# A hybrid diffusion step on one core: modulation by columns in the expert norms, the rows of h finished on GpSimd, a router in column groups

## The chip, the cores and the metric

The kernel runs on one core of a Trainium2 chip. The metric is the device time of one execution in microseconds (us). Three runs of the kernel before took 1223.38, 1224.53 and 1227.70 us; the median is 1224.53 us. The execution that the profiler recorded took 1224.34 us.

## The reference, cut to what matters

The step takes 128 context tokens and 256 latent tokens (384 together, model width 1024) through two trunk layers. Layer 0 mixes tokens by neighbourhood attention and by Hyena long convolutions, layer 1 by a gated recurrence in two directions. Each layer ends with a mixture of experts (MoE):

```python
h = rmsnorm(x, norm_g[l, 1]) * (1 + sc2) + sh2     # sc2, sh2: one row of 1024 per kind of token
scores = sigmoid(h @ router_w)                     # 16 experts in 4 groups
sel = scores + router_b
group_score = top_k(sel by group, 2).sum(-1)
best = argmax(group_score)                         # one group of 4 experts
idx = top_k(where(in_group, sel, -inf), 2)         # two experts of that group
gates = scores at idx / their sum
act = silu(h @ w_gate[e]) * (h @ w_up[e]) * gates
x = x + g2 * (act @ w_down[e])
```

The modulation rows (shift, scale and gate of each half layer) come from a product of the condition vectors with `ada_w`. All numbers are float32. The weights of the 16 experts of a layer are 48 transfers of 2 MB.

## The kernel before, in words

The program is written by hand for five engines: each has its own instruction stream, runs it in order, and waits on semaphores. Tokens lie in three chunks of 128 rows (chunk 0: context, chunks 1 and 2: latent). The parts of one MoE stage, in the order in which they run, with the lines of the kernel before:

- **Norm.** ScalarE takes the sum of squares and the root of a chunk (`sumsq`, L1018 and L1020). VectorE inverts the root and makes `h` in rows, the modulation included, in two operations over 128x1024 a chunk (`norm`, L1345 and L1347). TensorE transposes the chunk (`transposes`, L612), and ScalarE and VectorE copy one half each to `hT` (`transposed`, L1039 and L1354).
- **Router.** TensorE multiplies `hT` with the 16 router columns, eight products a chunk (`router`, L497), ScalarE takes the sigmoid (L1048), VectorE selects the two experts of each token in some forty small steps (`router`, L1395 to L1428). The stage of matmuls named `keep_clock` (L588) computes nothing that is used.
- **Positions.** TensorE counts, by products with a triangle and with ones, which place each token has at its expert (in `moe`, L497), VectorE turns this into counts and places (L1438 to L1450), signals `pos_ready`, and, after a branch on the largest count, makes the selection matrices `place` (L1496 and L1499).
- **Gather.** TensorE gathers the rows of `h` by products with `place` into a buffer ordered by expert, six units of 12 matmuls (`gather`, L698).
- **Experts.** For each expert two products for gate and up (L717), SiLU on ScalarE (L1092), a product on VectorE (L1527), a transposition (L732) and the down product (L749). An expert with more than 64 tokens does each product twice. GpSimd stores the results and gathers them back by token (L463 to L473).

SyncE issues the expert weights (L316, L318, L323). They lie in two buffers for gate, up and down each, in the memory that the mixers use too, so the first transfer waits until the last `x` of the mixer is written (L1376). After five transfers the sixth waits until TensorE has used the gate weights of the first expert.

A product in float32 stands in the trace as two matmul instructions, a transposition as one. The other norm of each layer already has its modulation by columns: the rows are only divided by the root (`scaled`, L1336), and the transposed copies, four a half chunk, multiply and add one column of scale and shift (L1042 and L1358).

## Time and profile before

| | us |
|---|---|
| median of three runs | 1224.53 |
| profiled execution | 1224.34 |
| its span, first to last instruction | 1222.7 |
| VectorE makes the last rows of h, layer 0 (ends) | 393.1 |
| first gather matmul, layer 0 | 425.15 |
| first gather matmul, layer 1 | 927.35 |

The profile gives a busy share of 86% for TensorE's matmuls, 29% for VectorE, 19% for ScalarE and 10% for GpSimd, a mean granted TensorE clock of 0.928 of full speed, and 263 GB/s over the DMA queues. A row of the timeline merges like instructions that follow each other; "PEld" is TensorE's weight load, which runs beside its matmuls, and "SPq" is SyncE's sequencer issuing a transfer. Times are from the start of the span. Lines named L... are those of the kernel before unless the text says otherwise.

### The profile page before, as it was taken

How to read it: one execution, taken by the hardware profiler on the slowest of the kernel's cores; microseconds unless marked ns; L12 is line 12 of the kernel's file. 1: busy time of each engine (PE TensorE's matmuls, PEld its weight loads, DVE VectorE, ACT ScalarE, POOL GpSimd, SP SyncE). 2: the span in 40 equal slices, each digit the busy share in tenths (PEclk: the TensorE clock that was granted, in tenths of full speed). 3: DMA queues.
4: the chain of work that ended last, by engine and by line, in shares of the span. 5: the costliest groups of instructions: out<-in, count | busy, mean ns of one | idle time of the engine just before them, and what ended most of it. 6: DMA issues, size and time to landing. Idle time of an engine off the chain costs nothing.

```text
span 1222.7 us, 14613 instructions
## 1 busy us (share of the span) xinstructions
PE 1057.3 (86%) x5446; PEld 580.7 (47%) x5447; DVE 356.1 (29%) x741; ACT 230.9 (19%) x430; POOL 117.8 (10%) x188
## 2 busy tenths in 40 slices
PE   4898999978998899998889639996988998999780
PEld 1233555425454676554445325553465664555440
DVE  3522310363836610000000064378254000000004
ACT  1230110100412011111001051793110111001012
POOL 5003320003000100001000240000000001001002
PEclk9899999988999699999889969998978999999995
DMA  8789592247573548999999962211080999999974
GB/s 307 271 314 252 196 326 82 87 147 279 210 260 135 213 181 323 357 409 413 413 413 414 353 250 77 69 69 69 0 344 11 405 402 410 413 373 398 414 306 163
DMA packets 118424, 321.73 MB, mean 263 GB/s; under 512 B 8680, under 2 KB 9769, under 8 KB 111642
## 3 DMA queue, kind: packets, MB, share of 16 engines
q1 hardware_dynamic: 105584, 286.32, 61.4%
q0 software_dynamic: 10016, 32.64, 8.0%
q10 hardware_dynamic: 2762, 1.92, 0.6%
q8 instruction: 42, 0.69, 0.2%
q14 instruction: 20, 0.16, 0.0%
HBM read 304.50 MB, written 16.36 MB: 262 GB/s over the span
## 4 chain that ended last, share of the span: by engine, by line
PE 63%; DMA 14%; DVE 8%; SPq 5%; ACT 4%; issue 3%; DVEq 2%; POOL 0%; ACTq 0%; POOLq 0%
PE ps L497 21%; PE ps L717 18%; PE ps L749 7%; PE ps L628 7%; DMA W<-in_moe_w_up 7%; PE ps L698 6%; SPq L318 2%; DMA W<-in_a_in_w 2%; PE ps L527 2%; SPq L323 2%; DMA W<-in_ada_w 1%; DMA mods<-in_hy_d 1%; PE ps L514 1%; DMA mods<-in_ada_w 1%; DMA W<-y_rows,row_i 1%
## 5 line engine op out<-in xcount | busy, mean ns | idle before, releaser
L497 PE MATMUL ps<-hT,W 128*128 128x384 f32 (+1 forms) x596 | 201.9, 498 | 5.3 <-ACT hT L1042 3.4
L717 PE MATMUL ps<-W,hT 128*64 128x256 f32 x1280 | 149.1, 394 | 18.6 <-DMA W<-in_moe_w_up 18.5
L497 PEld LDWEIGHTS ps<-hT,W 128*128 128x128 f32 x596 | 113.8, 193 | 92.9 <-issue 12.4
L717 PE MATMUL ps<-W,mods 128*64 128x256 f32 x1152 | 134.9, 395 | 14.5 <-DMA W<-in_moe_w_up 10.9
L749 PE MATMUL ps<-W,mods 128*64 128x512 f32 x608 | 136.3, 593 | 2.6 <-ACT mods L1102 2.6
L1527 DVE TENSOR_TENSOR mods<-mods,ps 128x256 f32<-128x256 f32 x38 | 15.5, 420 | 401.0 <-ACT mods L1092 401.0
L717 PEld LDWEIGHTS ps<-W,hT 128*64 128x64 f32 x1280 | 94.5, 142 | 69.1 <-issue 28.2
L717 PEld LDWEIGHTS ps<-W,mods 128*64 128x64 f32 x1152 | 85.1, 143 | 60.6 <-issue 24.0
L628 PE MATMUL ps<-W,hT 128*128 128x512 f32 x192 | 86.0, 605 | 10.3 <-DVE hT L1757 9.2
L467 POOL DMA_DIRECT2D y_rows<-hT x52 | 27.3, 525 | 613.2 <-ACT hT L1123 610.9
L749 PEld LDWEIGHTS ps<-W,mods 128*64 128x64 f32 x608 | 43.1, 137 | 77.0 <-issue 73.5
L698 PE MATMUL ps<-E,h 128*128 128x256 f32 x288 | 68.2, 397 | 4.3 <-DVE E L1499 4.3
L698 PEld LDWEIGHTS ps<-E,h 128*128 128x128 f32 x288 | 56.2, 198 | 17.2 <-DVE E L1499 6.1
L628 PEld LDWEIGHTS ps<-W,hT 128*128 128x128 f32 x192 | 36.5, 193 | 58.2 <-issue 56.7
L1092 ACT ACTIVATE mods<-ps 128x256 f32<-128x256 f32 x32 | 12.2, 382 | 183.4 <-PE ps L717 183.4
L497 PE MATMUL ps<-h,W 128*128 128x512 f32 (+2 forms) x120 | 38.6, 483 | 7.6 <-DVE h L1305 6.1
L588 PE MATMUL ps<-const 128*128 128x512 f32 x70 | 39.9, 728 | 2.8 <-ACT hT L1123 1.2
L497 PE MATMUL ps<-W 64*128 64x128 f32 (+5 forms) x180 | 36.5, 400 | 4.0 <-DVE W L1620 4.0
L497 PEld LDWEIGHTS ps<-W 64*128 64x128 f32 (+2 forms) x180 | 25.7, 206 | 21.4 <-issue 11.2
L1123 ACT ACTIVATE hT<-ps 128x512 f32<-128x512 f32 x32 | 19.1, 596 | 80.5 <-PE ps L749 80.5
L527 PE MATMUL ps<-mods,scT 128*2 128x512 f32 x192 | 26.0, 622 | 8.7 <-DMA mods<-in_ada_w 8.4
L612 PE MATMUL ps<-const,h 128*128 128x128 f32 x72 | 12.6, 339 | 24.1 <-DVE h L1336 21.1
(270 smaller groups left out, 929.6 us busy)
## 6 DMA issues: line engine op xcount, KB each, us to landing
W<-in_moe_w_gate SPq DMA_DIRECT2D x32, 2048.0 KB, 12.3
W<-in_moe_w_up SPq DMA_DIRECT2D x32, 2048.0 KB, 14.4
W<-in_moe_w_down SPq DMA_DIRECT2D x32, 2048.0 KB, 16.0
mods<-in_ada_w SPq DMA_DIRECT2D x30, 1024.0 KB, 4.9
W<-in_ada_w SPq DMA_DIRECT2D x18, 1024.0 KB, 8.6
W<-in_a_in_w SPq DMA_DIRECT2D x6, 2048.0 KB, 14.2
mods<-mod_rows POOLq DMA_DIRECT2D x4, 2048.0 KB, 12.0
W<-in_c_in_w SPq DMA_DIRECT2D x4, 2048.0 KB, 12.6
```

The source lines that it names most:

```text
L318: sp.dma_start(wu[b], wu_d[e]).then_inc(gu_ld[b], 16)
L323: sp.dma_start(wd[b], wd_d[e]).then_inc(dn_ld[b], 16)
L467: pool.dma_start(dst[0, a, :, 0:1, :], y_h[64 * a:64 * a + 64, b, 0:1]).then_inc(q[f"y_st{b}"], 16)
L497: last = nc.tensor.matmul(out, a, b, start=(i == 0), stop=(i == len(pairs) - 1))
L527: last = nc.tensor.matmul(ps[32 * j:32 * j + 2, 7 - b % 2, :], lhs, ada_w1[p % 2][:, j * 512:(j + 1) * 512], start=(k == 0), stop=(k == KD ...
L588: nc.tensor.matmul(ps[:, bank, :], ident, const[:, 0:512], start=True, stop=True)
L628: m_ = nc.tensor.matmul(ps[:, t, :], catT[:, k, c * P:(c + 1) * P], wout[:, k, half * 512:(half + 1) * 512], start=first and k == ks[0], s ...
L698: last = nc.tensor.matmul(ps[:, bank, col:col + 2 * P], h[:, c, P * (4 * (u % 2) + k):P * (4 * (u % 2) + k) + P], place[:, u // 2 % 2, c, ...
L717: last = nc.tensor.matmul(ps[64 * fh:64 * fh + 64, B_GU[r], col:col + 256], tok[:, k // 4, k % 4, :], w[:, k, 256 * fh:256 * fh + 256], st ...
L749: last = nc.tensor.matmul(ps[64 * dh:64 * dh + 64, B_DN[r], :], actT_h[:, r, k % 2, 64 * (k // 2):64 * (k // 2) + 64], wd[b][:, k, 512 * d ...
L1123: A(y_h[:, b, 0, :], ps[:, B_DN[0], :], ACT.Copy).then_inc(q["y_ev"], 1)
L1527: return V.tensor_tensor(act_h[:, r, :], silu_h[:, r, :], ps[:, B_GU[r], 256:512], ALU.mult)
```

## The change

Seven edits, all in the MoE stages of both layers:

1. The expert norm divides rows by the root only (`scaled`), and the modulation is applied in the copies after the transposition, by columns. These columns come from `mod_rows` in memory: GpSimd loads 16 rows of 128 for each kind of token (`column_rows`), TensorE transposes them, and VectorE copies them to `modC` (`columns`).
2. The gather still reads modulated rows: GpSimd multiplies `h` by the scale row and adds the shift row in place, after the transposition of each chunk (`h_rows`), and the first gather waits for all three chunks.
3. The router product is done in four column groups of the array, with the 16 router columns padded to 32 as the weights and 256 or 128 tokens as the moving side. Each group holds the sum over two of the eight slices of the model width; a copy on ScalarE and one product with stacked identities (`fold4`) add the four.
4. Eight operations of the selection become two, one copy goes, and the signal to TensorE comes before the gates are made.
5. Nine products for the positions become four over 64 columns, on a buffer with zeros at both sides. The steps after them are rearranged, and `place` of the first unit is made before the branch.
6. Table loads of ScalarE move forward: a 1-column activation with Sqrt, Sigmoid or SiLU stands before the place where each is needed. `ada_rows(1, 2)` moves from ahead of the router of layer 0 to the experts.
7. The third gather unit moves behind the gate and up products of the second expert, right ahead of the fourth.

The semaphores of the branch for more than 128 tokens an expert, which isn't taken here, are renamed; that is left out below.

TensorE in layer 0, from the transposition to the position product. In these rows `const` with `h` is a transposition, `rw` the router columns, `const` alone `keep_clock`. The kernel before:

```order
L612 MATMUL ps<-const,h 128x128 [waits norm_h]
L612 MATMUL ps<-const,h 128x128 x7
L497 MATMUL ps<-rw,hT 128x16 [waits tr_dve,tr_act,rw_ld]
L497 MATMUL ps<-rw,hT 128x16 x7
L612 MATMUL ps<-const,h 128x128 [waits norm_h]
L612 MATMUL ps<-const,h 128x128 x7
L497 MATMUL ps<-rw,hT 128x16 [waits tr_dve,tr_act,rw_ld]
L497 MATMUL ps<-rw,hT 128x16 x7
L497 MATMUL ps<-rw,hT 128x16 [waits tr_dve,tr_act,rw_ld]
L497 MATMUL ps<-rw,hT 128x16 x7
```

The same place in the changed kernel:

```order
L665 MATMUL ps<-const,h 128x128 [waits norm_h]
L665 MATMUL ps<-const,h 128x128 x7
L665 MATMUL ps<-const,h 128x128 [waits norm_h]
L665 MATMUL ps<-const,h 128x128 x7
L637 MATMUL ps<-hT,rw 32x256 [waits tr_act,tr_dve,rt_pad,rw_ld]
L637 MATMUL ps<-hT,rw 32x256 x7
L637 MATMUL ps<-hT,rw 32x128 [waits tr_act,tr_dve,rt_pad,rw_ld]
L637 MATMUL ps<-hT,rw 32x128 x7
L646 MATMUL ps<-const,E 128x16 [waits rt_part]
L646 MATMUL ps<-const,E 128x16 x2
```

The transposition of the last chunk no longer stands behind a router product of the first, the router has 16 products of 32 output rows in place of 24 of 128, and three fold products follow that wait for ScalarE's copy.

GpSimd in layer 0, between the loads for the second layer's modulation (`c<-in_norm_g`) and the expert loop (`counts`). The kernel before:

```order
L395 DMA c<-in_norm_g 1x16x32 x4
L401 DMA mod_rows<-c 3x1x512 x8
L453 TENSOR_LOAD counts
L453 COMPARE_AND_BRANCH
L454 UNCONDITIONAL_BRANCH
```

The same place in the changed kernel:

```order
L409 DMA c<-in_norm_g 1x16x32 x4
L432 TENSOR_TENSOR h<-h,mods 128x1024
L434 TENSOR_TENSOR h<-h,mods 128x1024
L432 TENSOR_TENSOR h<-h,mods 128x1024
L434 TENSOR_TENSOR h<-h,mods 128x1024
L432 TENSOR_TENSOR h<-h,mods 128x1024
L434 TENSOR_TENSOR h<-h,mods 128x1024
L415 DMA mod_rows<-c 3x1x512 x8
L424 DMA rows_m<-mod_rows 16x128 x4
L491 TENSOR_LOAD counts
```

Six operations over 128x1024 and four small loads stand ahead of the expert loop of GpSimd.

TensorE at the first two experts of layer 0, without the rows of the second half of an expert (`E,h` is a gather, `W` the gate and up products). The kernel before:

```order
L717 MATMUL ps<-W,mods 64x256 x32
L698 MATMUL ps<-E,h 128x256 [waits pc_ev_l0,p_ready_l0]
L698 MATMUL ps<-E,h 128x256 x11
L735 COMPARE_AND_BRANCH [waits tr_ev_l0,act_ready_l0]
L732 MATMUL ps<-const,mods 128x128 x2
L717 MATMUL ps<-W,hT 64x256 x32
L698 MATMUL ps<-E,h 128x256 [waits pc_ev_l0,p_ready_l0]
L698 MATMUL ps<-E,h 128x256 x11
```

The same place in the changed kernel:

```order
L771 MATMUL ps<-W,mods 64x256 x32
L789 COMPARE_AND_BRANCH [waits tr_ev_l0,act_ready_l0]
L786 MATMUL ps<-const,mods 128x128 x2
L771 MATMUL ps<-W,hT 64x256 x32
L752 MATMUL ps<-E,h 128x256 [waits pc_ev_l0,p_ready_l0]
L752 MATMUL ps<-E,h 128x256 x11
L752 MATMUL ps<-E,h 128x256 [waits pc_ev_l0,p_ready_l0]
L752 MATMUL ps<-E,h 128x256 x11
```

The transposition of the first expert's activations follows its gate and up products directly, and two gathers follow each other.

The core of the diff:

```diff
+        def mod_col(i, v_, k, c):
+            if i == 0:
+                return modT[:, v_, k, c:c + 1]
+            at = (0, 0, 32, 48)[i] + (16 if i == 1 else 32) * c + 8 * v_ + k
+            return modC[:, at:at + 1]
...
+            def column_rows(l):
+                pool.wait_ge(s["mod_st"], 128 * (l + 1))
+                for c in range(2):
+                    for g, v_ in enumerate((3,) if l == 0 else (0, 3)):
+                        r = 16 * c if l == 0 else 32 * c + 16 * g
+                        pool.dma_start(rows_m[r:r + 16, :], mod_d[l, c, v_ * D:(v_ + 2) * D].rearrange("(r p) -> r p", p=P)).then_inc(s["col_ld"], 16)
+
+            def h_rows(i):
+                pool.wait_ge(s["mod_dma"], 32 * ((i + 1) // 2))
+                for c in range(TC):
+                    m = min(c, 1)
+                    pool.wait_ge(s["tr_mm"], 6 * i + 2 * c + 2)
+                    gp.tensor_tensor(h[:, c, :], h[:, c, :], mods[:, m, 4, :], ALU.mult)
+                    pool.drain()
+                    gp.tensor_tensor(h[:, c, :], h[:, c, :], mods[:, m, 3, :], ALU.add).then_inc(s["h_rows"], 1)
...
-            def router(i, c):
+            def router(i, c0_, c1_):
                 pe.wait_ge(s["rw_ld"], 32)
-                pe.wait_ge(s["tr_act"], 3 * i + c + 1)
-                pe.wait_ge(s["tr_dve"], 3 * i + c + 1)
-                last = mm(ps[:, c, 0:NE], [(hT[:, k, c * P:(c + 1) * P], rw[:, k, :]) for k in range(KD)])
-                if c == TC - 1:
+                pe.wait_ge(s["rt_pad"], 1)
+                pe.wait_ge(s["tr_act"], 3 * i + c1_)
+                pe.wait_ge(s["tr_dve"], 3 * i + c1_)
+                for k in range(2):
+                    for j in range(4):
+                        last = nc.tensor.matmul(ps[32 * j:32 * j + 32, 6, c0_ * P:c1_ * P], rw[:, 2 * j + k, :],
+                                                hT[:, 2 * j + k, c0_ * P:c1_ * P], start=(k == 0), stop=(k == 1))
+                if c1_ == TC:
                     last.then_inc(s["rt_mm"], 1)
 
+            def router_fold(i):
+                pe.wait_ge(s["rt_part"], (i + 1) // 2)
+                for c in range(TC):
+                    last = nc.tensor.matmul(ps[:, c, 0:NE], rt_part[:, c * P:(c + 1) * P], fold4, start=True, stop=True)
+                last.then_inc(s["rt_mm"], 1)
...
             def transposes(i):
-                if i == 1:
-                    pe.wait_ge(s["ada_row"], 5)
-                    keep_clock(5, 6)
-                    mod_transposes(mrow1, 6)
-                elif i:
-                    keep_clock(5, 7)
+                if i:
+                    if i < 3:
+                        pe.wait_ge(s["modt_ev"], 2)
+                    keep_clock(3 if i % 2 else 5, 7 if i == 3 else 6)
...
             def moe(l):
-                pe.wait_ge(s["ada_row"], 6)
-                keep_clock(7, 7)
+                keep_clock(7, 5)
                 pe.wait_ge(s["rt_sig"], l + 1)
                 pe.wait_ge(s["rt_gates"], l + 1)
-                for c in range(TC):
-                    mm(ps[:, c, 0:NE], [(ones, R["t1"][:, a, :]) for a in range(c)] + [(tri, R["t1"][:, c, :])])
-                mm(ps[:, 3, 0:NE], [(ones, R["t1"][:, a, :]) for a in range(TC)]).then_inc(s["pos_mm"], 1)
-                keep_clock(3, 7)
+                mm(ps[:, 3, 0:64], [(ones, t1pad[:, 32:96]), (ones, t1pad[:, 16:80]), (ones, t1pad[:, 0:64]),
+                                    (tri, t1pad[:, 48:112])]).then_inc(s["pos_mm"], 1)
+                keep_clock(3, 5)
                 pe.wait_ge(s["pos_ready"], l + 1)
...
                     def gather(u):
+                        if u == 0:
+                            pe.wait_ge(s["h_rows"], 3 * (l + 1))
...
                     gather(0)
                     gather(1)
                     gate_up(0, 0, count(0))
-                    gather(2)
-                    body(0, gathers=(3, 4))
-                    body(1, gathers=(5,))
+                    body(0, gathers=((2, 3), (4,)))
+                    body(1, gathers=((5,),))
...
             def sumsq(i, given=None, base=0):
+                if i:
+                    A(small[:, 40 + i:41 + i], eps_c, ACT.Sqrt)
...
+                if i % 2:
+                    A(small[:, 32 + i:33 + i], eps_c, ACT.Sigmoid)
...
-                    if i % 2:
-                        A(hT[:, 0:4, c * P:(c + 1) * P], ps[:, bank[2 * c], :].rearrange("p (k t) -> p k t", k=4), ACT.Copy).then_inc(s["tr_act"], 1)
-                    else:
...
+                    for k in range(4):
+                        last = A(hT[:, k, c * P:(c + 1) * P], ps[:, bank[2 * c], k * P:(k + 1) * P], ACT.Identity,
+                                 bias=mod_col(i, 0, k, min(c, 1)), scale=mod_col(i, 1, k, min(c, 1)))
+                    last.then_inc(s["tr_act"], 1)
 
             def moe(l):
-                act.wait_ge(s["rt_mm"], l + 1)
+                act.wait_ge(s["rt_mm"], 2 * l + 1)
+                A(rt_part, ps[:, 6, 0:T], ACT.Copy).then_inc(s["rt_part"], 1)
+                act.wait_ge(s["rt_mm"], 2 * l + 2)
                 A(R["sc"], ps[:, 0:TC, 0:NE], ACT.Sigmoid).then_inc(s["rt_sig"], 1)
+                A(small[:, 48 + l:49 + l], eps_c, ACT.Silu)
...
+            def columns(l):
+                n = 32 * (l + 1)
+                v.wait_ge(s["modt_mm"], l + 2)
+                V.tensor_copy(modC[:, 32 * l:32 * l + n], ps[:, 6 + l, 0:n]).then_inc(s["modt_ev"], 1)
...
             def router(l):
+                V.memset(t1pad[:, 0:48], 0.0)
...
+                V.tensor_copy(slot2[:, 0:P], slot_row)
+                V.tensor_scalar(slot2[:, P:2 * P], slot_row, float(P), None, ALU.add)
...
-                for o in range(EPG):
-                    V.tensor_tensor(m4[:, :, :, o], g4[:, :, :, o], gin, ALU.mult)
-                v.drain()
-                for o in range(EPG):
-                    V.tensor_tensor(m4[:, :, :, o], m4[:, :, :, o], geq, ALU.add)
-                v.drain()
...
+                V.tensor_tensor(mf, gf, gin_o, ALU.mult)
+                v.drain()
+                V.tensor_tensor(mf, mf, geq_o, ALU.add)
+                v.drain()
...
-                V.tensor_copy(R["w"], R["t1"])
-                v.drain()
-                V.tensor_tensor(R["t1"], R["t1"], R["t2"], ALU.add)
+                V.tensor_tensor(R["t1"], R["w"], R["t2"], ALU.add).then_inc(s["rt_gates"], 1)
...
+                V.tensor_tensor_scan(off_b[:, 1:17], ones[:, 0:NE], total_n, 0.0, ALU.mult, ALU.add)
+                V.tensor_reduce(cnt_f, total_n[0:1], AX.X, ALU.max)
+                V.tensor_copy(counts[:, 0:NE], total_n[0:1])
+                v.drain()
+                V.tensor_tensor(pos_s, pos_c, off_b[:, None, 0:NE].broadcast_to([P, TC, NE]), ALU.add)
+                V.tensor_copy(counts[:, NE:2 * NE], off_b[0:1, 0:NE])
+                V.tensor_copy(counts[:, 2 * NE:2 * NE + 1], cnt_f)
+                V.tensor_tensor(posm, R["t1"], pos_c, ALU.mult)
+                v.drain().then_inc(s["pos_ready"], 1)
+                V.tensor_tensor(slot_t, hots, pos_s[:, None, :, :].broadcast_to([P, 2, TC, NE]), ALU.mult)
+                v.drain()
+                V.tensor_reduce(slot_j[0], slot_t, AX.X, ALU.add)
...
+                places(0)
...
             gated(0)
-            norm(1, 3)
+            scaled(1, h)
             transposed(1)
-            ada_rows(1, 2, mrow1, mrow1, gt1)
-            mod_columns(1, 6)
-            moe(0)
+            moe(0, lambda: ada_rows(1, 2, mrow1, mrow1, gt1))
+            columns(1)
```

## Rows read from the trace of the kernel before

**Rows 1.** Chain of waits: start us, us, what held it.

```profile
561.86 4.49 SPq L318
```

**Rows 2.** Timeline, issues of expert weights: start us, us, engine, line, operation, [idle before].

```profile
395.50 4.86 SPq L323 DMA_DIRECT2D W<-in_moe_w_down  x1
...
442.89 0.37 SPq L316 DMA_DIRECT2D W<-in_moe_w_gate  x1
...
945.13 0.37 SPq L316 DMA_DIRECT2D W<-in_moe_w_gate  x1
```

**Rows 3.** Stretch: us, busy us of PE, PEld, DVE, ACT, POOL, PEclk, DMA share, GB/s.

```profile
416.00:419.00 3.00, 3.00 (x13) 2.85 (x14) 0.36 (x3) 0.00 (x0) 0.00 (x0) 0.50 0.00 0
```

**Rows 4.** Timeline of layer 0, norm and router products.

```profile
386.16 0.29 ACT L1020 ACTIVATE small<-small 128x1 f32<-128x1 f32 x1
...
391.91 1.23 DVE L1347 TENSOR_TENSOR h<-h,mods 128x1024 f32<-128x1024 f32 x1
...
399.74 6.13 PE L497 MATMUL ps<-rw,hT 128*128 128x16 f32 x28
...
406.15 0.21 DVE L1395 TENSOR_TENSOR E<-E,rbias 128x48 f32<-128x48 f32 x1 [1.54 <-ACT E L1048]
```

**Rows 5.** Timeline of layer 0, selection to first gather.

```profile
409.26 0.42 DVE L1409 TENSOR_TENSOR E<-E 128x12 f32<-128x12 f32 x4 [0.43 <-issue]
...
413.61 0.21 DVE L1420 TENSOR_TENSOR E<-E 128x48 f32<-128x48 f32 x1
...
415.05 3.47 PE L497 MATMUL ps<-E,const 128*128 128x16 f32 x18 [1.56 <-DVE gates L1428]
...
418.56 0.20 DVE L1438 TENSOR_TENSOR E<-E,ps 128x48 f32<-128x48 f32 x1 [3.66 <-PE ps L497]
...
423.80 1.29 DVE L1499 SCALAR_TENSOR_TENSOR E<-E 128x256 f32<-128x256 f32 x3
...
425.15 12.31 PE L698 MATMUL ps<-E,h 128*128 128x256 f32 x48 [1.94 <-DVE E L1499]
```

**Rows 6.** Timeline, keep_clock of both layers, then layer 1's last root and first gather.

```profile
405.71 7.78 PE L588 MATMUL ps<-const 128*128 128x512 f32 x14
...
418.37 4.85 PE L588 MATMUL ps<-const 128*128 128x512 f32 x6
...
908.19 9.12 PE L588 MATMUL ps<-const 128*128 128x512 f32 x14
...
888.90 0.29 ACT L1020 ACTIVATE small<-small 128x1 f32<-128x1 f32 x1
...
927.35 12.31 PE L698 MATMUL ps<-E,h 128*128 128x256 f32 x48 [2.33 <-DVE E L1499]
```

**Rows 7.** VectorE groups by shape: count, busy us, mean ns.

```profile
L1336 DVE TENSOR_SCALAR h<-x,small 128x1024 f32<-128x1024 f32 x3 | 2.3, 753 | 0.2
```

**Rows 8.** Timeline, 12 modulated copies on ScalarE in layer 1.

```profile
720.90 4.55 ACT L1042 ACTIVATE hT<-ps,modT 128x128 f32<-128x128 f32 x12 [0.63 <-PE ps L612]
```

**Rows 9.** Chain of waits: products in four column groups.

```profile
125.41 1.83 PE ps L514 x16
```

**Rows 10.** Timeline, VectorE beside GpSimd near the start, and GpSimd's two-input operations.

```profile
10.49 0.35 DVE L1282 TENSOR_SCALAR mods<-mods 64x384 f32<-64x384 f32 x1
...
17.03 0.95 POOL L413 MEMSET c<- 64x1024 f32 x1
...
17.28 0.91 DVE L1282 TENSOR_SCALAR mods<-mods 64x384 f32<-64x384 f32 x1
...
147.99 8.76 POOL L437 TENSOR_TENSOR E<-E,const 128x448 f32<-128x448 f32 x8
```

**Rows 11.** Timeline of layer 0, the first expert.

```profile
439.02 7.13 PE L717 MATMUL ps<-W,mods 128*64 128x256 f32 x64 [1.56 <-issue]
...
446.49 1.28 ACT L1092 ACT_TABLE_LOAD   x1 [7.97 <-PE ps L717]
...
448.20 0.42 DVE L1527 TENSOR_TENSOR mods<-mods,ps 128x256 f32<-128x256 f32 x1 [5.55 <-ACT mods L1092]
```

More of the change, by code:

```diff
@@ L764, in body @@
                             if b < len(gathers):
-                                gather(gathers[b])
+                                for u in gathers[b]:
+                                    gather(u)
                             down(i, b, n[b])
@@ L1448, in moe, with places @@
-                V.tensor_copy(cnt_f[:, NE:2 * NE], off_a[0:1, :])
-                v.drain()
-                V.tensor_copy(counts[:, :], cnt_f)
-                v.drain().then_inc(s["pos_ready"], 1)
+                def places(j):
+                    if j > 1:
+                        v.wait_ge(q["pc_mm"], 2 * j - 2)
+                    for c in range(TC):
+                        V.tensor_scalar(place[:, j % 2, c, :], slot2, slot_j[j][:, 0, c:c + 1], None, ALU.is_equal)
+                    v.drain()
+                    for c in range(TC):
+                        last = V.scalar_tensor_tensor(place[:, j % 2, c, :], slot2, slot_j[j][:, 1, c:c + 1],
+                                                      place[:, j % 2, c, :], ALU.is_equal, ALU.add)
+                    last.then_inc(q["p_ready"], 1)
@@ L1490, in count @@
                         return v.value_load(counts[0:1, bass.ds(e, 1)])
-                    def places(j):
-                        if j > 1:
-                            v.wait_ge(q["pc_mm"], 2 * j - 2)
-                        for c in range(TC):
-                            V.tensor_scalar(place[:, j % 2, c, :], slot2, slot_j[j][:, 0, c:c + 1], None, ALU.is_equal)
-                        v.drain()
-                        for c in range(TC):
-                            last = V.scalar_tensor_tensor(place[:, j % 2, c, :], slot2, slot_j[j][:, 1, c:c + 1],
-                                                          place[:, j % 2, c, :], ALU.is_equal, ALU.add)
-                        last.then_inc(q["p_ready"], 1)
                     def staged(e, b):
```

213 lines of the change are left out of this document (105 added, 108 removed).

## The prediction

> **What bounds the kernel now.** I read the chain of waits first, then SyncE's issues, then the timeline of the stage between a mixer and its experts, in both layers. In the chain the reader is to see that layer 0 lies on TensorE from its first gather at 425.15 until 561.86, where it passes to the issues of expert weights [rows 1, 5]. In SyncE's timeline the fifth transfer goes out at 395.50 and the sixth only at 442.89, in layer 1 at 945.13 [rows 2]: the sixth waits for the first gate product, some 18 us behind the first gather. From 416 to 419 the DMA engines move nothing [rows 3], so the stream is idle for at least 442.9 - 416 = 27 us. If the first gather starts X earlier, gate product, stream and experts all start X earlier, up to X = 27 us. So I work out the new start of the first gather, layer by layer, and add what is lost behind it.
>
> The starting point is the last root of the norm: it ends at 386.16 + 0.29 = 386.45 in layer 0 [rows 4] and at 889.19 in layer 1 [rows 6]. The first gather follows 38.7 us later in layer 0 and 38.2 us later in layer 1. Nothing ahead of the root moves on the path, but for one transposition of 32 columns between two output products of layer 0, for which I take 0.2 us.
>
> **The change part by part, layer 0.**
>
> Norm, copies and router. Before, VectorE ends its rows at 393.14, the router products end at 405.87, and the selection starts at 406.15 [rows 4]. Three divisions by the root at 0.75 us [rows 7] replace six operations, and end near 387.6; the modulated copies on ScalarE then set the pace. Behind the root stand a table load of 1.28 [rows 11], a one-column activation of 0.29 and twelve copies in 4.55 [rows 8]: 386.45 + 6.12 = 392.6. VectorE's half lies beside it. The last router products are 16 instructions of 128 columns in four groups; 16 of 512 columns took 1.83 [rows 9], so the bounds are a quarter of that, 0.5, and 16 x 0.219 = 3.5 at the spacing of the old products [rows 4]. I take 1.3, near the lower, since these use the groups. ScalarE's copy over 384 columns lies between one and three copies of rows 8 (0.38 to 1.14); I take 0.6. The fold is six instructions at 0.219, 1.3; the sigmoid 0.3; four handovers 0.3. The selection starts at 392.6 + 3.8 = 396.4, 9.75 us earlier. The table loads that go from the path are in this sum.
>
> Selection. Before it takes 406.15 to 415.05 [rows 4, 5]. The signal now follows the step at 413.61, which ends at 413.82, with 0.14 for the handover: 7.8 us. Two groups of four steps at 0.42 each become two steps of 0.21 [rows 5], -0.4; a copy with its drain goes, -0.26. New: 7.1 us.
>
> Positions. 18 instructions took 3.47, 0.193 each [rows 5]; eight take 1.55 at 1.2 GHz and about half of that at 2.4 GHz.
>
> Places. From 418.56 to the gather at 425.15 VectorE took 6.6 us [rows 5]. Now about ten small steps in four rounds (1.9, at the 0.2 to 0.3 us of such a step), three comparisons (0.95) and the last three at 1.29 [rows 5] stand there, and the branch comes later: 4.15 us.
>
> TensorE's own queue. keep_clock stands ahead of the position products: 14 instructions, 7.78 us in layer 0 and 9.12 in layer 1 [rows 6]. Started near 396.0 it ends between 403.8 and 405.1, about 1 us later than 396.4 + 7.1 = 403.5. Behind the positions, six more and the branch must be through before the gather: 4.85 us at 1.2 GHz [rows 6], and about 1 us for the branch (under 1.94, TensorE's idle time ahead of the old gather [rows 5]).
>
> GpSimd's six operations. This decides the forecast. Eight operations with two inputs over 448 columns took 8.76, 1.095 each [rows 10]; by columns that is 2.5 us for 1024, so six take 15.0. They may start when the first chunk is transposed and VectorE has done its last division, near 387.5, and end near 403. The gather comes later, so their own length is hidden. What they do to VectorE is not: its selection falls from 396.4 on into the same time. The trace shows once that the two engines shut each other out: VectorE's step of 0.35 took 0.91 when it started 0.25 after a GpSimd memset, and ended 0.2 behind it [rows 10]. No row shows a two-input VectorE step beside a GpSimd operation that reads. The bounds are no effect, and a halt of every such step until the running GpSimd operation ends. I take the second, since rows 10 is the only row of both engines on one memory at once where the step was fit to collide. By it VectorE gets in one or two steps between two GpSimd operations; these end at 403.7, and 6.6 of the 7.1 us of selection are still to do: 410.3. The Trainium skill, page "SBUF — State Buffer", section "Who interferes with whom", says that a VectorE instruction with both inputs in SBUF contends with a GpSimd instruction that reads SBUF, and that the loser stands still for the whole instruction of the other. By that rule the time is the forecast below; without it, the first rival. No run here shows the case itself.
>
> TensorE then idles from 404.5 to 410.3. After an idle time of 1.56 us before, its position products took 0.193 each and the granted clock of the stretch behind it was 0.50, the 1.2 GHz level [rows 3, 5]; I take that level. Positions end at 410.3 + 0.1 + 1.55 = 411.95, keep_clock at 416.8, the branch at 417.8; VectorE is ready at 416.1. First gather: 417.8 in place of 425.15, X = 7.35.
>
> Layer 1. The same distance from the root, 31.35 us, gives 889.19 + 31.35 = 920.55 in place of 927.35 [rows 6], X = 6.8.
>
> Behind the first gather. The transposition of the first expert's activations follows its gate product at once, and must wait for SiLU and VectorE: the old product ends at 446.15, VectorE's step at 448.62 [rows 11]; without the table load of 1.28 that leaves 1.2 us, which a gather covered. The fourth gather now follows the third into the same banks and waits for its copy; the wait of that kind ahead of the first gate product was 1.56 [rows 11]. The two come to between 0 (if the earlier release of the second expert's weights gives it back) and 2.8 a layer; I take 2.2, since TensorE holds the chain there. `ada_rows(1, 2)` lies beside the second expert's products, GpSimd's stores and column loads ahead of its first result store, due some 20 us later. `columns(1)` adds 0.2 ahead of the next norm.
>
> **The sum.** 7.35 + 6.8 - 2 x 2.2 - 0.2 - 0.2 = 9.35 us. Against the profiled execution (1224.34, span 1222.7 and 1.6 around it; the median of the runs is 1224.53, 0.2 more) this gives 1215.0 us.
>
> **The rivals.**
> Free ports: VectorE and GpSimd don't disturb each other here. Then TensorE sets the positions at 404.5; they take 1.1, the places 4.15: first gather at 409.8, X = 15.4, in layer 1 by the same distance 14.9. Less the same 4.8: 25.5 us, 1198.8 us. For it: small steps use little of a port. Against it: rows 10.
>
> No gain: the clock eats it. The first two gathers took 12.31 us for 48 instructions, some of them at 1.2 GHz [rows 5]; if TensorE idles longer ahead of them and they run at that level to the end, they take some 9 us more. In one layer that takes the 9.35 away: 1224, with a range of 1220 to 1228 us. Against it: keep_clock stands ahead of them as before.
>
> Slower: GpSimd's rows come last. The gather waits for them, so from (422.7 - 387.5) / 6 = 5.9 us an operation on, the layer is no faster than before. At 7 us, were each halted by VectorE as often as it halts VectorE, they end at 429.5, and both layers lose 4.4 + 2.2: 1238 us. Against it: 1.095 us for 448 columns.
>
> That the expert stream would not follow the gather is against rows 2 and 3; I count it with the no-gain case.
>
> **How the numbers follow.** The forecast has a chance of 0.55, with a range of its own of 1208 to 1220; free ports 0.34 (1196 to 1203); no gain 0.08; slower 0.03. I give 1215 with a range of 1197 to 1220, which leaves out a small part of the free-ports case and the last two. A measurement of this kernel tells about 0.3%, 3.7 us, from no change. Faster by more than that takes the first two and a little of the third: 0.92; within it 0.05; slower 0.03.
>
> **What the profile after would show.** The selection starting near 396.4 and 899 supports the first part; a start later than 399 would make column groups or copies dearer. VectorE's small steps stretched to 1 to 2.5 us while GpSimd's six operations run, and ending right behind them, support the halt; steps of 0.2 us throughout refute it, and the first gather then starts near 410 and 913. The sixth transfer must move with the first gather by the same amount. The forecast is wrong if GpSimd's operations are far from 2.5 us, or if the third and fourth gather wait for more than 3 us.

## The result and the profile after

The changed kernel takes 1235.97 us (median of four runs, 1235.37 to 1239.47) against 1224.64 for the kernel before (1223.38 to 1227.7): a ratio of 1.0097, 95% interval 1.0080 to 1.0113. It is 11.3 us slower, where 9.35 us faster was forecast, and lies outside the range of 1197 to 1220. The profiled execution took 1239.47 us with a span of 1237.8, the slowest of the four, so the differences of the table below add up to 15.1 us. Lines named L... in rows of a later kernel are that kernel's own.

The table cuts both spans at the same events, read from the timelines. "Last x" is the end of VectorE's last addition into x ahead of a MoE (128x1024, 1.23 us), "first down" the first down product of expert 0.

| stretch, us | before | after | difference |
|---|---|---|---|
| start to last x, layer 0 | 384.92 | 390.44 | +5.52 |
| to the first gather | 40.23 | 34.81 | -5.42 |
| to the first down | 45.87 | 49.13 | +3.26 |
| to last x, layer 1 | 416.63 | 425.06 | +8.43 |
| to the first gather | 39.70 | 33.99 | -5.71 |
| to the first down | 38.98 | 40.66 | +1.68 |
| to the end | 256.37 | 263.71 | +7.34 |

So the change does gain at both first gathers, and loses a little behind them. Of the 3.26 us in layer 0, 1.7 belong to the clock: from 448 to 450 us the granted clock was 0.50, the 1.2 GHz level, and the second expert's gate and up products took 15.72 us in place of 14.03. TensorE had waited 1.51 us before that; a run below with the same wait kept 1.00 there, so the wait alone does not explain it. The 21 us that turn the sign are in the three stretches that the change hardly touches: the start, and the two expert streams.

A stretch in the middle of layer 0's experts, where the weights bound both kernels: us, busy us of each engine, PEclk, DMA share, GB/s. Before:

```profile
600.00:620.00 20.00, 16.67 (x122) 9.29 (x120) 0.85 (x2) 1.36 (x3) 1.04 (x2) 0.91 1.04 412
```

After, the same stretch, and four microseconds ahead of the first gather:

```profile
421.00:425.00 4.00, 3.46 (x5) 1.01 (x3) 3.71 (x14) 0.00 (x0) 0.00 (x0) 0.64 0.02 6
600.00:620.00 20.00, 12.80 (x84) 6.62 (x82) 0.85 (x2) 2.34 (x5) 2.09 (x4) 0.91 1.04 397
```

The DMA share, 1.04, says that the 16 engines are full both times, but they move 397 GB/s in place of 412: the same transfers take 3.8% longer. Ahead of the gather the stream still stands still, as in [rows 3].

SyncE's timeline after, the rows that answer to [rows 2], and the place of the chain of waits that answers to [rows 1]:

```profile
401.40 5.15 SPq L337 DMA_DIRECT2D W<-in_moe_w_down  x1
441.28 0.37 SPq L330 DMA_DIRECT2D W<-in_moe_w_gate  x1
...
949.54 0.37 SPq L330 DMA_DIRECT2D W<-in_moe_w_gate  x1
```

```profile
565.11 7.38 SPq L332
```

Counted from the last x, the sixth transfer goes out 50.8 us behind it in layer 0, where [rows 2] has 58.0, and 50.1 in layer 1 where it was 57.5. That is 7.1 and 7.4 us earlier: it followed the gather, and gained some 1.7 us more because the first two gathers took 10.60 us (layer 0) and 10.78 (layer 1) in place of 12.31. The chain passes from TensorE to the transfers at 565.11, 174.7 us behind the last x; the 561.86 of [rows 1] is 176.9 behind it. So at the hand-over 2.3 us of the gain are still there. From there on the transfers set the pace, at the lower rate.

GpSimd's timeline after, layer 0:

```profile
392.65 2.72 POOL L432 TENSOR_TENSOR h<-h,mods 128x1024 f32<-128x1024 f32 x1 [101.83 <-PE ps L665]
401.76 2.44 POOL L434 TENSOR_TENSOR h<-h,mods 128x1024 f32<-128x1024 f32 x1 [6.38 <-issue]
404.16 2.34 POOL L432 TENSOR_TENSOR h<-h,mods 128x1024 f32<-128x1024 f32 x1
...
411.42 2.36 POOL L434 TENSOR_TENSOR h<-h,mods 128x1024 f32<-128x1024 f32 x1
```

The steps take 2.34 to 2.72 us, against 2.5 forecast. But the second starts 6.38 us behind the end of the first, with no releaser in the profile (`issue`), so the six end at 413.78, 23.3 us behind the last x (the forecast had 18.8). VectorE's selection beside them:

```profile
401.07 0.21 DVE L1453 TENSOR_TENSOR E<-E,rbias 128x48 f32<-128x48 f32 x1 [3.73 <-ACT E L1108]
...
402.60 1.63 DVE L1434 TENSOR_TENSOR E<-E 128x12 f32<-128x12 f32 x1
404.30 2.23 DVE L1436 TENSOR_TENSOR E<-E,const 128x12 f32<-128x12 f32 x1
406.60 0.17 DVE L1438 TENSOR_REDUCE E<-E 128x3 f32<-128x12 f32 x1
406.84 2.17 DVE L1440 TENSOR_TENSOR E<-E 128x12 f32<-128x12 f32 x1
409.08 2.22 DVE L1463 TENSOR_SCALAR E<-E 128x12 f32<-128x12 f32 x1
411.38 0.21 DVE L1468 TENSOR_TENSOR E<-E 128x48 f32<-128x48 f32 x1
411.66 2.19 DVE L1470 TENSOR_TENSOR E<-E 128x48 f32<-128x48 f32 x1
...
417.36 0.21 DVE L1476 TENSOR_TENSOR E<-E 128x48 f32<-128x48 f32 x1
```

A step of 12 columns takes up to 2.23 us and ends with the GpSimd step beside it; the reduction between keeps its 0.17. From the end of GpSimd's work on each step takes 0.2. TensorE behind the selection, the rows that answer to [rows 5]:

```profile
417.72 1.94 PE L536 MATMUL ps<-E,const 128*128 128x64 f32 x8 [10.82 <-DVE E L1476]
419.45 5.01 PE L627 MATMUL ps<-const 128*128 128x512 f32 x6
425.25 10.60 PE L752 MATMUL ps<-E,h 128*128 128x256 f32 x48 [0.80 <-issue]
```

### The profile page after: what moved, and what is told of

It is laid out like the page before. It is cut to its first block, busy times and chain, and to the rows that moved or that the text cites. A ratio compares the mean times of both kernels' runs of the same rounds, so it can differ in the third digit from the quotient of the medians.

```text
span 1237.8 us, 14527 instructions
## 1 busy us (share of the span) xinstructions
PE 1033.7 (84%) x5396; PEld 556.4 (45%) x5397; DVE 367.4 (30%) x739; ACT 238.6 (19%) x458; POOL 149.7 (12%) x207
## 4 chain that ended last, share of the span: by engine, by line
PE 60%; DMA 16%; DVE 8%; SPq 6%; ACT 5%; issue 3%; DVEq 2%; POOL 0%; ACTq 0%; POOLq 0%
PE ps L536 18%; PE ps L771 17%; DMA W<-in_moe_w_up 7%; PE ps L682 7%; PE ps L803 7%; PE ps L752 5%; DMA mods<-in_ada_w 4%; SPq L332 3%; SPq L337 2%; DMA W<-in_a_in_w 2%; PE ps L566 2%; DMA mods<-in_hy_d 1%; ACT hT L1100 1%; PE ps L553 1%; SPq L330 1%
## 5 line engine op out<-in xcount | busy, mean ns | idle before, releaser
L771 PE MATMUL ps<-W,hT 128*64 128x256 f32 x1280 | 153.6, 403 | 26.2 <-DMA W<-in_moe_w_up 25.7
L682 PE MATMUL ps<-W,hT 128*128 128x512 f32 x192 | 85.9, 604 | 10.3 <-DVE hT L1810 9.2
L752 PE MATMUL ps<-E,h 128*128 128x256 f32 x288 | 64.9, 383 | 3.7 <-ACT mods L1138 2.4
L432 POOL TENSOR_TENSOR h<-h,mods 128x1024 f32<-128x1024 f32 x6 | 14.5, 2412 | 261.0 <-PE ps L665 261.0
L627 PE MATMUL ps<-const 128*128 128x512 f32 x62 | 32.9, 682 | 1.6 <-DVE W L1420 0.8
```

Source lines behind the costliest of these rows:

```text
L627: nc.tensor.matmul(ps[:, bank, :], ident, const[:, 0:512], start=True, stop=True)
L682: m_ = nc.tensor.matmul(ps[:, t, :], catT[:, k, c * P:(c + 1) * P], wout[:, k, half * 512:(half + 1) * 512], start=first and k == ks[0], s ...
L752: last = nc.tensor.matmul(ps[:, bank, col:col + 2 * P], h[:, c, P * (4 * (u % 2) + k):P * (4 * (u % 2) + k) + P], place[:, u // 2 % 2, c, ...
L771: last = nc.tensor.matmul(ps[64 * fh:64 * fh + 64, B_GU[r], col:col + 256], tok[:, k // 4, k % 4, :], w[:, k, 256 * fh:256 * fh + 256], st ...
```

## Why the transfers are slower: where their destination starts

In both programs the buffers of a partition lie one behind the other: const, rbias, x, h, hT, mods, W. The change lengthens const by 16 columns for `fold4`, 64 bytes, so everything behind it starts 64 bytes higher. In the kernel before, x, mods and W start at a multiple of 512 bytes; after, 64 bytes beyond one. Four runs move the starts and no instruction.

The first gives the old kernel the new starts.

```diff
         rbias = sb("rbias", NE)[:, :]
+        sb("pad", 16)
         x = sb("x", TC * D)[:, :].rearrange("p (c d) -> p c d", c=TC)
```

> The kernel before with one unused buffer of 64 bytes a partition ahead of x, so that x, h, mods and W start 64 bytes higher in each partition (at 64 instead of 0 beyond a multiple of 512), as they do in the changed kernel, whose constants are 64 bytes longer; nothing else differs. Theory 1 (the start of the destination in the partition sets the rate of the weight transfers): the rate in the saturated stretch of layer 0's experts falls from 413 GB/s to about 397, the start-up and both expert streams get longer by what they got longer in the changed kernel (about 5.5 us, 7 to 8 us and 7 us), and the time is 1240 to 1248 us against 1224.6. Rival (the lower rate belongs to the chip or the day, or to something else in the change): the rate stays at 413 and the time within 0.3% of 1224.6.

1245.42 us against 1225.23: 1.0171, interval 1.0145 to 1.0197. The same stretch:

```profile
600.00:620.00 20.00, 16.84 (x116) 9.04 (x112) 0.85 (x2) 1.32 (x3) 1.04 (x2) 0.83 1.04 395
```

The old instructions with buffers 64 bytes higher move 395 GB/s. In the cuts of the table its two gathers and first downs stay within 0.45 us of before; the last x comes 10.3 us later, and the two streams take 6.8 and 7.3 us more.

The second gives the new kernel the old starts: scT and modC, 448 bytes, are allocated ahead of x.

```diff
         rbias = sb("rbias", NE)[:, :]
+        scT = sb("scT", 16)
+        modC = sb("modC", 96)
         x = sb("x", TC * D)[:, :].rearrange("p (c d) -> p c d", c=TC)
...
-        scT = sb("scT", 16)
...
-        modC = sb("modC", 96)
```

> The changed kernel with its two small buffers scT and modC (448 bytes a partition) allocated ahead of x, so that x, h, mods and W start at a multiple of 512 bytes again, as in the kernel before; no instruction differs. Theory 1 (destination start sets the rate): the rate goes back to about 413 GB/s and the time falls from 1236 to about 1218 us (1216 to 1221): the gain that its trace shows at the first gather, 5.4 and 5.7 us, less about 3.3 and 1.7 us behind it. Rival: 1236 us with 397 GB/s.

1221.06 us, ratio 0.9966 (0.9948 to 0.9984): now faster than before, though less than expected.

```profile
600.00:620.00 20.00, 15.23 (x100) 7.78 (x98) 1.27 (x3) 1.75 (x4) 1.04 (x2) 0.91 1.04 412
```

The rate is back. Theory 1 stands in both directions: 64 bytes of placement cost the old kernel 20.2 us and the new one 14.9 (1235.97 - 1221.06). Two more runs ask which boundary counts; `gates` (192 bytes) or scT alone (64) goes ahead of x.

> The changed kernel with its buffer of gates (192 bytes a partition) allocated ahead of x, so that x, h, mods and W start 256 bytes beyond a multiple of 512; no instruction differs. If a start at a multiple of 256 is enough for the higher rate: 413 GB/s in the saturated stretch and about 1221 us. If it takes a multiple of 512: 397 GB/s and about 1236 us.

> The changed kernel with its buffer scT (64 bytes a partition) allocated ahead of x, so that x, h, mods and W start 128 bytes beyond a multiple of 512; no instruction differs. If a start at a multiple of 128 is enough for the higher rate: 413 GB/s and about 1221 us. If it takes 256 or more: about 397 GB/s and 1236 us; a rate between the two would say that the cost goes by the number of bytes beyond the boundary.

At 256 beyond a multiple of 512 the time is 1220.35 us (0.9966, 0.9950 to 0.9983), at 128 it is 1236.06 (1.0098, 1.0079 to 1.0116). The stretch at 256:

```profile
600.00:620.00 20.00, 18.24 (x136) 9.73 (x134) 1.27 (x3) 1.75 (x4) 1.05 (x2) 0.97 1.04 412
```

and at 128:

```profile
600.00:620.00 20.00, 17.47 (x104) 9.15 (x102) 0.85 (x2) 1.36 (x3) 1.04 (x2) 0.78 1.04 398
```

A start at a multiple of 256 is enough here, one at 128 is not, and 64 and 128 cost the same. The single packets of SyncE's queue in layer 0's experts show what the price goes by. They are rows of 2048 bytes (gate and up) and of 4096 (down), and their median time in the traces is:

| start beyond a multiple of 512, bytes | 2048 bytes, ns | 4096 bytes, ns |
|---|---|---|
| 0 (before, and the changed kernel put right) | 84 | 159 |
| 256 | 84 | 159 |
| 64 (the old kernel, and the new one) | 88 | 164 |
| 128 | 88 | 164 |

So a row pays some 4 to 5 ns more whatever its length and whatever the offset, and longer rows lose a smaller share. The Trainium skill, page "DMA: Bandwidth & Descriptors", section "How a descriptor splits into AXI transactions", says of a descriptor that does not begin at a 256-byte boundary that its first transaction starts at the boundary below it, and that the bytes ahead of it are fetched and still cost beats; it speaks of reading, and these runs move the side that is written. The boundary agrees with these runs. The amount does not: counted in the page's beats, a row of 2048 bytes would take 66 in place of 64 at 64 (an estimate, 3% more) and 68 at 128 (6%), and the packets show 5% at both.

In this stretch nearly all that moves is weights into W, so the loss here is W's. Elsewhere it is not the same 4%: from 100 to 113 us, where transfers into W and mods run beside small loads of GpSimd, the rate is 290 GB/s before, 294 in the changed kernel put right, and 247 and 250 at 64 bytes, with the engines full each time. Why the loss is larger there, and how it divides among the moved buffers, was not tried.

## What GpSimd's rows cost

All further kernels have the buffers at a multiple of 512 bytes, and are compared with the 1221.06 us of that run. The runs come from three sessions, in which the kernel before took 1225.23, 1224.43 and 1223.69 us, so a difference across sessions is uncertain by one or two us.

First the price of the rows: the six steps are left out, and the experts gather rows without modulation.

```diff
-                    gp.tensor_tensor(h[:, c, :], h[:, c, :], mods[:, m, 4, :], ALU.mult)
-                    pool.drain()
-                    gp.tensor_tensor(h[:, c, :], h[:, c, :], mods[:, m, 3, :], ALU.add).then_inc(s["h_rows"], 1)
+                    pool.sem_inc(s["h_rows"], 1)
```

> The changed kernel with x, h, mods and W at a multiple of 512 bytes, and without GpSimd's six row steps in both layers: the rows that the experts gather stay unmodulated, that part of the computation is left out. Theory of the prediction (VectorE's steps with two inputs in SBUF stand still while a GpSimd step runs): without them the selection ends about 9 us earlier in each layer, the first gather moves with it, and the time is 15 to 19 us under that of the kernel with the rows (1199 to 1203 us where that is 1218). Rival (the steps are long for another reason, or the gain is lost behind the gather): under 5 us.

1207.02 us, 14.0 under the kernel with rows. The first gather comes 28.2 and 26.7 us behind the last x, in place of 35.6 and 34.0: 7.3 earlier in each layer. VectorE's step of 12 columns (now L1434) and the first gathers:

```profile
397.93 0.17 DVE L1434 TENSOR_TENSOR E<-E,const 128x12 f32<-128x12 f32 x1
```

```profile
413.38 13.31 PE L750 MATMUL ps<-E,h 128*128 128x256 f32 x48 [4.92 <-DVE E L1514]
```

0.17 us in place of 2.23: the halt is GpSimd's doing. The gain stays a little under the 15 to 19 expected: TensorE now idles 4.92 us ahead of the gathers, which then take 13.31 us in place of 10.60 (12.78 in place of 10.81 in layer 1).

Then the gap of 6.38 us (5.07 in layer 1) between GpSimd's first and second step. It ended just as VectorE took up the selection, so the first guess, theory 2 below, was that VectorE's last copy keeps GpSimd out.

```diff
+                V.tensor_copy(slot2[:, 0:P], slot_row)
+                V.tensor_scalar(slot2[:, P:2 * P], slot_row, float(P), None, ALU.add)
                 V.memset(t1pad[:, 0:48], 0.0)
                 V.memset(t1pad[:, 96:112], 0.0)
                 V.memset(off_b[:, 0:1], 0.0)
-                V.tensor_copy(slot2[:, 0:P], slot_row)
-                V.tensor_scalar(slot2[:, P:2 * P], slot_row, float(P), None, ALU.add)
```

> The kernel of the run before with VectorE's five preparing steps ahead of the selection in another order: the copy and the scaled copy of the slot row first, the three memsets last. In the changed kernel GpSimd's second row step starts 6.4 us (layer 0) and 5.1 us (layer 1) after its first ended, just when VectorE takes up its selection. Theory 2 (VectorE's last copy keeps the port it shares with GpSimd until VectorE's next instruction of another kind): with a memset behind it GpSimd's second step starts near 397.5 and 906.5 on the changed kernel's clock, its six steps end 3 to 4 us earlier in each layer, the selection's end likewise, and the time is about 7 us under the run before (1211 where that is 1218). Rival (GpSimd waits for its own instructions or its own drain): nothing moves, time within 0.3% of the run before.

Theory 2 falls. 1219.36 us (0.9962, 0.9944 to 0.9980) is the same as the run before, and the gap is unmoved, GpSimd's timeline in layers 0 and 1:

```profile
396.66 2.34 POOL L434 TENSOR_TENSOR h<-h,mods 128x1024 f32<-128x1024 f32 x1 [6.38 <-issue]
```

```profile
896.82 2.34 POOL L434 TENSOR_TENSOR h<-h,mods 128x1024 f32<-128x1024 f32 x1 [5.07 <-issue]
```

A gap that is the same to 0.01 us when VectorE's steps stand in another order, and come a microsecond earlier in layer 0, points to GpSimd itself. The next run lets GpSimd do a small product and sum long before.

```diff
+        warm = sb("warm", 2)[:, :]
...
+                gp.memset(warm, 0.0)
+                pool.drain()
+                gp.tensor_tensor(warm[:, 0:1], warm[:, 0:1], warm[:, 1:2], ALU.mult)
+                pool.drain()
+                gp.tensor_tensor(warm[:, 0:1], warm[:, 0:1], warm[:, 1:2], ALU.add)
+                pool.drain()
                 pool.wait_ge(s["mod_dma"], 32 * ((i + 1) // 2))
```

> The changed kernel with x, h, mods and W at a multiple of 512 bytes; ahead of its row steps, long before they are due, GpSimd now does one product and one sum of one column each on a small buffer of its own. In the changed kernel and in the two variants GpSimd's second row step (the first sum) starts 6.38 us after the first ended in layer 0 and 5.07 us in layer 1, in each run the same to 0.01 us, whatever VectorE does. Theory (the first sum behind a product makes GpSimd fetch or set up something once, and it stays): the gaps fall under 0.5 us, the six steps end 5 to 6 us earlier, the selection's end 3 to 5 us earlier in each layer, and the time is 6 to 10 us under 1221. Rival (the gap belongs to the first drain behind a large step, or to these instructions' own place in the program): gaps and time unchanged.

1212.76 us (0.9897, 0.9880 to 0.9914). The gaps are gone from the row steps, and 8.3 us of the time with them (7.6 against the 1220.35 of the run at 256 bytes, the same instructions in the same session). But one now stands ahead of the small product, here and in layer 1 (6.89 us), GpSimd's timeline:

```profile
293.39 0.19 POOL L431 TENSOR_TENSOR warm<-warm 128x1 f32<-128x1 f32 x1 [7.42 <-issue]
...
388.66 2.72 POOL L439 TENSOR_TENSOR h<-h,mods 128x1024 f32<-128x1024 f32 x1 [94.75 <-PE ps L672]
391.53 2.36 POOL L441 TENSOR_TENSOR h<-h,mods 128x1024 f32<-128x1024 f32 x1
```

It stands ahead of a product, so it is not "the first sum behind a product"; what both gaps follow is the first drain behind GpSimd's own transfer issues. These need not be recent: in the changed kernel the idle 101.83 us ahead of the first step lie between the last issue and the drain, and the gap is 6.38 us even so. So one run puts nothing but that drain early.

```diff
             def h_rows(i):
+                pool.drain()
                 pool.wait_ge(s["mod_dma"], 32 * ((i + 1) // 2))
```

> The changed kernel with x, h, mods and W at a multiple of 512 bytes, and one bare drain on GpSimd ahead of its row steps, long before they are due (about 290 and 727 us). With the small product and sum there, the gap of 6.4 and 5.1 us went from the row steps, and one of 7.4 and 6.9 us stood ahead of the small product, behind the first drain. Theory (the first drain behind GpSimd's transfer issues takes 5 to 7 us, and can be paid early): the gap between the first and the second row step falls under 0.5 us in both layers and the time is 1211 to 1215 us. Rival (GpSimd fetches or sets up something for the arithmetic itself): the gaps of 6.4 and 5.1 us stay, and the time is 1221.

1212.65 us (0.9915, 0.9889 to 0.9941), as with the small steps within the intervals. GpSimd's timeline, layer 0 and layer 1:

```profile
386.52 2.71 POOL L433 TENSOR_TENSOR h<-h,mods 128x1024 f32<-128x1024 f32 x1 [103.14 <-PE ps L666]
389.38 2.35 POOL L435 TENSOR_TENSOR h<-h,mods 128x1024 f32<-128x1024 f32 x1
```

```profile
883.00 2.35 POOL L433 TENSOR_TENSOR h<-h,mods 128x1024 f32<-128x1024 f32 x1 [159.75 <-PE ps L666]
885.50 2.36 POOL L435 TENSOR_TENSOR h<-h,mods 128x1024 f32<-128x1024 f32 x1
```

The gap belongs to the first drain and can be paid where nobody waits. That it is the transfers, among all that lies ahead of that drain, is not shown, and what the drain waits for stays open. With it early, the first gather comes 9.6 and 8.8 us earlier than before the change, against 4.7 and 5.7 without it.

## What the moved gather costs

```diff
                     gate_up(0, 0, count(0))
-                    body(0, gathers=((2, 3), (4,)))
+                    gather(2)
+                    body(0, gathers=((3,), (4,)))
```

ScalarE's evictions follow in the same way.

> The changed kernel with x, h, mods and W at a multiple of 512 bytes, and with the third gather (and its eviction on ScalarE) back where the kernel before has it, ahead of the first expert's activation transposes and of gate_up(1). In the traces the way from the first gather's start to the first down product takes 45.9 and 39.0 us before, and 47.4 and 40.7 us in the changed kernel, although its first gather runs at the higher clock (10.6 us against 12.3). Theory (the moved gather costs on TensorE what it no longer covers: 1.5 us ahead of the first activation transposes and 1.2 us for the eviction between gathers 3 and 4): this way gets 2.5 to 3 us shorter in each layer and the time falls by 3 to 5 us against 1221 (1216 to 1218). Rival (the earlier gate_up(1) frees its weight buffer 5 us earlier, and the transfers behind it carry the time): no change or up to 3 us slower, the seventh transfer 5 us later.

1214.0 us (0.9917, 0.9894 to 0.9940): 7.1 us less, or 6.4 less than the run at 256 bytes in the same session. From first gather to first down it takes 44.16 and 37.14 us in place of 47.38 and 40.69, 3.2 and 3.55 less. TensorE's timeline with the gather moved (the run at a multiple of 512):

```profile
440.90 0.44 PE L786 MATMUL ps<-const,mods 128*128 128x128 f32 x2 [1.51 <-DVE mods L1587]
...
462.13 5.42 PE L752 MATMUL ps<-E,h 128*128 128x256 f32 x24 [1.21 <-ACT mods L1138]
```

and with it back:

```profile
440.34 5.45 PE L752 MATMUL ps<-E,h 128*128 128x256 f32 x24
445.62 0.38 PE L786 MATMUL ps<-const,mods 128*128 128x128 f32 x2
```

The two waits of 1.51 and 1.21 us are the ones that the prediction named; 0.5 of the 3.2 us is not traced to a wait. The earlier release of the second expert's weights gives nothing back that reaches the end.

## A version that beats both

Both repairs together, and then a variant in which VectorE multiplies by the modulation in the same step as by rstd, so that GpSimd has only the three sums and no drain between, and the copies after the transposition only add the shift:

```diff
-                    gp.tensor_tensor(h[:, c, :], h[:, c, :], mods[:, m, 4, :], ALU.mult)
-                    pool.drain()
...
-                    V.tensor_scalar(dst[:, c, :], x[:, c, :], rstd[:, c:c + 1], None, ALU.mult).then_inc(s["norm_h"], 1)
+                    if i % 2:
+                        V.scalar_tensor_tensor(dst[:, c, :], x[:, c, :], rstd[:, c:c + 1], mods[:, min(c, 1), 4, :], ALU.mult, ALU.mult).then_inc(s["norm_h"], 1)
...
-                                               mod_col(i, 1, k, m), mod_col(i, 0, k, m), ALU.mult, ALU.add)
+                                               1.0 if i % 2 else mod_col(i, 1, k, m), mod_col(i, 0, k, m), ALU.mult, ALU.add)
```

> The changed kernel with x, h, mods and W at a multiple of 512 bytes, the third gather back ahead of gate_up(1), and GpSimd's small product and sum ahead of its row steps. Theory (the two losses lie one behind the other on TensorE's path): the gains of 7.1 and 8.3 us add up, 1205 to 1207 us. Rival (the transfers carry the time once one of them is gone): 1211 to 1213.

> As the changed kernel with x, h, mods and W at a multiple of 512 bytes and the third gather back ahead of gate_up(1); the product of the rows with the modulation goes back to VectorE, in the same step as the product with rstd (1.28 us instead of 0.75, as in the kernel before), the columns get only the sum at their eviction, and GpSimd does three sums with no drain between them. Theory (the gap belongs to the drain): no gap, the three sums (3 x 2.35 us) are over when the selection starts, 1.6 us later than now, its steps run unhindered, the first gather comes about 5 to 6 us earlier than in the run with the gather moved back alone (1214) and the time is 1201 to 1205 us. Rival (the gap belongs to the second step): the sums end 6 us later and hinder the selection, 1206 to 1210.

> The run before with GpSimd's small product and sum ahead of its three sums. If the gap belongs to the drain: the same time as the run before to 0.3%. If it belongs to the second step: 3 to 6 us under it, and 1201 to 1205.

| kernel | us | ratio to before, interval |
|---|---|---|
| six steps, small product and sum early | 1204.87 | 0.9849, 0.9826 to 0.9872 |
| three sums | 1204.55 | 0.9845, 0.9823 to 0.9867 |
| three sums, small product and sum early | 1204.46 | 0.9847, 0.9825 to 0.9869 |

The two gains add up: 16.2 us under 1221.06, against 8.3 + 7.1 for each alone. The three sums run through with no drain and no gap, GpSimd's timeline:

```profile
388.64 7.98 POOL L432 TENSOR_TENSOR h<-h,mods 128x1024 f32<-128x1024 f32 x3 [103.63 <-PE ps L663]
```

and the small steps ahead of them change nothing, as the drain theory wants. In the run without the small steps the first gather comes 29.7 and 27.5 us behind the last x, earlier than the 30.8 and 30.9 of the six steps, but behind 4.81 us of idle TensorE, and takes 12.87 us in place of 10.60 (layer 0):

```profile
415.55 12.87 PE L750 MATMUL ps<-E,h 128*128 128x256 f32 x48 [4.81 <-DVE E L1519]
```

The three kernels can't be told apart. All are 19 us faster than the 1223.69 of the kernel before in their session.

## Why the prediction was wrong

- **The step that failed** is the sentence "If the first gather starts X earlier, gate product, stream and experts all start X earlier", together with "Nothing ahead of the root moves on the path". Both take it that every transfer keeps its duration. The start to the last x took 5.5 us more, and the stretches behind the first downs 8.4 and 7.3. The sum had no term for the place of the buffers, although const grows by 16 columns ahead of all of them (`fold4`). That term is +14.9 us here, more than the whole forecast gain, and of the other sign; the same shift alone costs the old kernel 20.2. The rival on the slower side had nothing to do with it: GpSimd's steps took 2.34 to 2.72 us, not 5.9, and ended 11.5 us ahead of the gather.
- **Without that term** the forecast of 1215 would have met 1221, just outside the range still, so 6 us are mis-sized elsewhere, in points below. None of the rivals held the cause, and the direction itself had a chance of 0.03.
- **Selection start:** near. It follows the last x by 10.6 and 9.9 us; the forecast's 396.4 and 899 put it at 11.5 and 11.4, so the sum was 0.9 and 1.5 us too long.
- **The halt:** right in kind; the length of a GpSimd step, 2.5 us, too. The rule of the Trainium skill that was weighed there, page "SBUF — State Buffer", section "Who interferes with whom", agrees with this trace: L1436, 2.23 us beside GpSimd and 0.17 without. Missed was the drain, which moved the last five steps 6.4 and 5.1 us later into the selection. Its end lay 27.1 and 26.5 us behind the last x, not 25.4, and X came to 5.4 and 5.7 us in place of 7.35 and 6.8 (4.7 and 5.7 with the buffers put right). With the drain paid early X is 9.6 and 8.8: the forecast was too high for the kernel as written, and too low for the halt alone.
- **Positions to gather:** right in length, 7.7 and 7.5 us from the selection's end to the first gather, forecast 7.5, with keep_clock and the branch last. The position products took 1.94 us, not the 1.55 of the sum, which priced 64 columns like 16; the branch took less than its 1 us.
- **Behind the gather:** the term of 2.2 us a layer is 3.2 and 3.55 by the run that undoes it, above the stated bound of 2.8. The net loss at the first down is only 1.5 and 1.7, since the first two gathers now take 10.60 and 10.81 us in place of the 12.31 of [rows 5], at a granted clock of 1.00 from 425 us on where the kernel before had 0.64 and 0.79 up to 431; this gain was not in the sum.
- **Hidden by the stream:** with the buffers put right, the stretches from the first down to the next last x and to the end are 1.7 and 1.5 us longer than before, as if part of the gain were lost in the streams. But in the other profiled kernels whose buffers start at 0 or 256 they range from 0.5 us shorter to 3.3 longer, and from 2.1 shorter to 2.3 longer, so this is not shown.
- **Rivals:** free ports is refuted by the halted steps. "The clock eats it" does not hold for the changed kernel, whose first gathers take 10.60 us, but something of the kind comes with earlier gathers: 13.31 us without the rows, 12.87 with three sums.

## What to carry to other kernels

Before costing a change step by step, look at what it does to the addresses: a few columns added to the first buffer can shift the destination of every later transfer, and in a kernel bound by its weights 4% of the rate outweighs all that was gained. Put large transfer destinations at a multiple of 256 bytes in the partition, and when a rate changes at a full DMA share, look at starts before looking at queues. Work that GpSimd does on SBUF (the on-chip memory) beside VectorE can be paid by VectorE, as here: keep it short, finish it ahead of VectorE's small steps, and pay its first drain early.

## What the runs showed of the hardware that was not expected

- The start of the destination: 412 GB/s at 0 and 256 bytes beyond a multiple of 512, 395 to 398 at 64 and 128, with the engines full each time; 4 to 5 ns more for each row of 2048 or 4096 bytes.
- Behind GpSimd's first drain after its own transfer issues stands a gap of 5.1 to 7.4 us (the cause is open); later drains leave gaps of 0.1 to 0.5 us.
- A VectorE step with one input in SBUF is halted by GpSimd too: TENSOR_SCALAR over 12 columns, 2.22 us. A reduction is not: in layer 1 one took 0.17 us from 914.82 on, in the middle of a GpSimd step from 914.62 to 916.96. GpSimd's own steps stay at 2.3 to 2.7 us throughout.
